# Latent attention with whole 64-dimension heads on neighbouring rows, and the rotary turn done by a constant product

## The edit

Each head's 64 rotary query dimensions now lie on 64 neighbouring rows, two heads to a tile, and the 64 rotary key dimensions lie twice in a single tile, once on each half of the rows. A score takes the half of both that belongs to its head. The swap of the halves with its sign, which the rotation needs, is a product with a constant 128x128 matrix; VectorE then forms x*cos + turned*sin. The down projection has seven lots. Buffers move and shrink with it.

```diff
+    put("turn", (r == c - 32) * (c // 32 % 2 == 1) - 1.0 * (r == c + 32) * (c // 32 % 2 == 0))
-    uq_cols = ... [halves(128, range(4 * j, 4 * j + 4), 192, o) for j in range(2) for o in (0, 32)])
+    uq_cols = ... [h * 192 + P + ar(HD) for h in range(8)])
-    down_cols = np.concatenate([ar(768), np.tile(768 + ar(32), 4), np.tile(800 + ar(32), 4)])
+    down_cols = np.concatenate([ar(768), np.tile(768 + ar(HD), 2)])
-        spread("down" if l == 0 else "qkv", 8, 2)
+        spread("down" if l == 0 else "qkv", 7 if l == 0 else 8, 2)
-            order += [("down", 8, 1), ...
+            order += [("down", 7, 1), ...
 # TensorE
+            def turned(key, event, src):
+                pe.wait_ge(*done(*event))
+                pe.wait_ge(*bank_free(key))
+                mm(bank_of(key)[:, 0:SEQ], cst("turn"), src, start=True, stop=True).then_inc(*mark("filled", key))
 # behind the two norm sums
+                turned(("tk", 0, 0), ("mla_down", 6), b2["KA"][:, 0, 0:SEQ])
 # behind the key projection, ahead of the value projection
+                for i in range(4):
+                    turned(("tm", i), ("mla_qr", i), b2["QR"][:, i, 0:SEQ])
 # scores of a head
+                    p, i = slice(HD * (h % 2), HD * (h % 2) + HD), h // 2
+                    KA, KR = b2["KA"][p, 0, :], b2["KR"][p, 0, :]
                         mm(bank, b2["QN"][:, h, q], b2["KN"][:, h, :], start=True, stop=False)
-                        for ab in range(2):
-                            kz = b2["KZ"][:, 2 * (h % 4) + ab, :]
-                            mm(bank[:, 0:SEQ], b2["QX"][:, 2 * (h // 4) + ab, q], kz[:, 0:SEQ], ...)
-                            last = mm(bank[:, SEQ:BOTH], b2["QR"][:, 2 * (h // 4) + ab, q], kz[:, SEQ:BOTH], ...)
+                        mm(bank[:, 0:SEQ], b2["QX"][p, i, q], KR, start=False, stop=False)
+                        mm(bank[:, SEQ:BOTH], b2["QR"][p, i, q], KA[:, SEQ:BOTH], start=False, stop=True)...
 # context queries
-                        for ab in range(2):
-                            last = mm(bank[:, 0:CTX], b2["QR"][:, 2 * (h // 4) + ab, q], b2["KZ"][...], ...)
+                        mm(bank[:, 0:CTX], b2["QR"][p, i, q], KA[:, SEQ:BOTH], start=False, stop=True)...
 # VectorE
+            def turn(dst, src, key, a, b):
+                v.wait_ge(*done("filled", key))
+                TTN(a, src, cst("cos2"), ALU.mult)
+                TTN(b, bank_of(key)[:, 0:SEQ], cst("sin2"), ALU.mult).then_inc(*freed(key))
+                v.wait_ge(*done("free", key))
+                return TTN(dst, a, b, ALU.add)
-                rope_keys(KAB, HF[:, 0:2, :], b2["KZ"], HF[:, 2:6, :], "mla_kz")
+                turn(b2["KR"][:, 0, :], b2["KA"][:, 0, 0:SEQ], ("tk", 0, 0), ...).then_inc(*mark("mla_kr", 0))
+                v.wait_ge(*done("mla_kr", 0))
                 for t in range(6):
                     ...  # query and key norms into CQ
-                for j in range(2):
-                    ins = rope(b2["QX"][:, 2 * j:2 * j + 2, :], b2["QR"][:, 2 * j:2 * j + 2, 0:SEQ], ...)
+                for i in range(4):
+                    turn(b2["QX"][:, i, :], b2["QR"][:, i, 0:SEQ], ("tm", i), ...).then_inc(*mark("mla_qx", i))
```

More of the change, by code:

```diff
@@ L69 @@
 _at = 0
-for _name, _w in (("ident", P), ("ones", P), ("heads64", P), ("mask_low", P), ("mask_up", P), ("chunk_up", P), ("tri_up", P),
+for _name, _w in (("ident", P), ("ones", P), ("heads64", P), ("turn", P), ("mask_low", P), ("mask_up", P), ("chunk_up", P), ("tri_up", P),
                   ("cos2", SEQ), ("sin2", SEQ),
@@ L149, in stage_table @@
         if l == 0:
-            order += [("down", 8, 1), ("uq", 6, 0), ("ukv", 4, 0), ("mlao", 8, 1)]
+            order += [("down", 7, 1), ("uq", 6, 0), ("ukv", 4, 0), ("mlao", 8, 1)]
         else:
@@ L289, in build @@
         GT = sb("GT", [P, 12, SEQ])
-        ARENA = 24100
+        ARENA = 23600
         arena_at = place["at"]
@@ L367, in hid_of @@
             return (HIDHI1, HIDLO1, S1) if first(tag) else (HIDHI, HIDLO, S)
-        b2 = carve([("QN", MLA_H, BOTH), ("QR", 4, BOTH), ("QX", 4, SEQ), ("KN", MLA_H, BOTH), ("KZ", 8, BOTH),
+        b2 = carve([("QN", MLA_H, BOTH), ("QR", 4, BOTH), ("QX", 4, SEQ), ("KN", MLA_H, BOTH), ("KA", 1, BOTH), ("KR", 1, SEQ), ("TMP", 4, SEQ),
                     ("VM", 4, 1024), ("CQ", 6, BOTH), ("PTX", 4, SEQ), ("PTC", 2, SEQ), ("NM", 1, 8), ("RS", 1, 8), ("RC", 1, 8)])
@@ L373, in build @@
         b2.update({k: v for k, v in carve([("SQ2", 6, BOTH)], n).items() if k != "end"})
-        n += MLA_H * BOTH + 8 * BOTH
+        n += MLA_H * BOTH + BOTH + 5 * SEQ
         b2.update({k: v for k, v in carve([("RM", 2, BOTH)], n).items() if k != "end"})
@@ L879, in mla_pe @@
                     plan.event["filled", ("lot", "ukv", 2 + half)] = plan.event["filled", key]
-                pe.wait_ge(*done("mla_kz", 3))
-                pe.wait_ge(*done("mla_qx", 1))
+                pe.wait_ge(*done("mla_kr", 0))
+                pe.wait_ge(*done("mla_qx", 3))
                 pe.wait_ge(*done("mla_v", (3, 1)))
@@ L890, in scores @@
                         mm(bank, b2["QN"][:, h, q], b2["KN"][:, h, :], start=True, stop=False)
-                        for ab in range(2):
-                            kz = b2["KZ"][:, 2 * (h % 4) + ab, :]
[L893 to L896, removed]
+                        mm(bank[:, 0:SEQ], b2["QX"][p, i, q], KR, start=False, stop=False)
+                        mm(bank[:, SEQ:BOTH], b2["QR"][p, i, q], KA[:, SEQ:BOTH], start=False, stop=True).then_inc(*mark("filled", ("ms", h, qt)))
                     for qt in range(2):
@@ L901, in scores @@
                         mm(bank[:, 0:CTX], b2["QN"][:, h, q], b2["KN"][:, h, SEQ:BOTH], start=True, stop=False)
-                        for ab in range(2):
-                            last = mm(bank[:, 0:CTX], b2["QR"][:, 2 * (h // 4) + ab, q],
-                                      b2["KZ"][:, 2 * (h % 4) + ab, SEQ:BOTH], start=False, stop=(ab == 1))
-                        last.then_inc(*mark("filled", ("ms", h, 2 + qt)))
+                        mm(bank[:, 0:CTX], b2["QR"][p, i, q], KA[:, SEQ:BOTH], start=False, stop=True).then_inc(*mark("filled", ("ms", h, 2 + qt)))
                 def transposes(h):
@@ L1223, in mla_act @@
             def mla_act():
-                for t in range(8):
+                for t in range(7):
                     key = ("down", t)
                     act.wait_ge(*lot_done("down", t))
[L1227 to L1231, removed]
+                    dst = b2["CQ"][:, t, :] if t < 6 else b2["KA"][:, 0, :]
+                    A(dst, bank_of(key), ACT.Copy).then_inc(*freed(key, "mla_down", t))
+                    if t + SLOTS < 7:
                         split_ahead("down", t)
@@ L1801, in rope_keys @@
                     TS(kz[:, 2 * j:2 * j + 2, :], kr, quarter[:, j:j + 1], None, ALU.mult).then_inc(*mark(name, j))
+            def turn(dst, src, key, a, b):
[4 more added lines that the diff above has]
+                return TTN(dst, a, b, ALU.add)
             def mla_dve():
-                KAB = b2["QX"].rearrange("p a b -> p (a b)").rearrange("p (a b) -> p a b", a=2)
-                for k in range(SLOTS):
+                for k in range(7 - SLOTS):
                     split_ahead("down", k)
-                v.wait_ge(*done("mla_down", 7))
-                rope_keys(KAB, HF[:, 0:2, :], b2["KZ"], HF[:, 2:6, :], "mla_kz")
+                turn(b2["KR"][:, 0, :], b2["KA"][:, 0, 0:SEQ], ("tk", 0, 0), b2["TMP"][:, 0, :], b2["TMP"][:, 1, :]).then_inc(*mark("mla_kr", 0))
+                v.wait_ge(*done("mla_kr", 0))
                 for t in range(6):
@@ L1813, in mla_dve @@
                     STT(b2["CQ"][:, t, :], b2["CQ"][:, t, :], g, b2["RM"][:, t // 4, :], ALU.mult, ALU.mult).then_inc(*mark("mla_c", t))
-                for j in range(2):
[L1815 to L1819, removed]
+                for i in range(4):
+                    turn(b2["QX"][:, i, :], b2["QR"][:, i, 0:SEQ], ("tm", i), b2["TMP"][:, 2 * (i % 2), :],
+                         b2["TMP"][:, 2 * (i % 2) + 1, :]).then_inc(*mark("mla_qx", i))
+                    v.wait_ge(*done("mla_qx", i))
                 def maxima(h):
@@ L2026 @@
     uq_cols = np.concatenate([h * 192 + ar(P) for h in range(8)]
-                             + [halves(128, range(4 * j, 4 * j + 4), 192, o) for j in range(2) for o in (0, 32)])
+                              + [h * 192 + P + ar(HD) for h in range(8)])
     ukv = g["mla_w_ukv_2"][0]
```

## The computation

```python
def project(h):
    d = h @ w_down                                   # 512 | 256 | 64
    cq = rms_norm_2(d[..., :512], q_norm)
    ckv = rms_norm_2(d[..., 512:768], kv_norm)
    k_rope = d[..., 768:]
    q = (cq @ w_uq).reshape(B, N, 8, 192)...         # 128 plain, 64 rotary
    kv = (ckv @ w_ukv)...
qr_x_rot = apply_rope(qr_x, cos, sin)                # sequence tokens only
kr_x_rot = apply_rope(kr_x, cos, sin)
scores(qn, qr, kn, kr) = (qn @ kn.T + qr @ kr.T) * scale
# a sequence query: softmax over scores(rotated q, sequence keys) and
# scores(unrotated q, context keys) together; a context query: context keys only
```

## Where the time went without the edit

| | |
|---|---|
| median of three runs | 2862.05 us |
| profiled execution: its own time, and its span | 2864.3 us, 2862.5 us |
| TensorE busy over the span | 2715.0 us (95%) |
| VectorE, ScalarE busy | 1645.2 us (57%), 1133.2 us (40%) |
| chain that ended last, by engine | PE 91%, DVE 4%, ACT 3%, issue 2%, DMA 1% |
| first scores of two successive heads, in the chain | at 1580.33 us and 1591.99 us |

### One profiled run, no edit

How to read it: one execution, slowest core, us unless ns; L and a number is a source line. 1 busy time by engine, 2 the same in 40 slices (tenths; PEclk the granted TensorE clock), 3 DMA queues, 4 the chain that set the end, 5 groups by cost and what they waited for, 6 DMA issues and landing times.

```text
span 2862.5 us, 39149 instructions
## 1 busy us (share of the span) xinstructions
PE 2715.0 (95%) x16098; PEld 2372.7 (83%) x16098; DVE 1645.2 (57%) x2699; ACT 1133.2 (40%) x1743; POOL 0.3 (0%) x5
## 2 busy tenths in 40 slices
PE   7999899899989989999899989999989999899898
PEld 6999899899979978888664868888868888778898
DVE  6656777665567765555541555555555444655654
ACT  6464444545544442222232432222232222345443
POOL 0000000000000000000000000000000000000000
PEclk9999999999999989999999999999999999999999
DMA  5443577444347744444411024445434444311554
GB/s 187 170 139 112 169 228 225 158 148 148 111 169 226 224 154 155 148 137 153 143 53 66 30 74 132 141 146 153 149 103 146 141 154 144 128 38 45 177 175 135
DMA packets 114049, 403.22 MB, mean 141 GB/s; under 512 B 12368, under 2 KB 15568, under 8 KB 113744
## 3 DMA queue, kind: packets, MB, share of 16 engines
q1 hardware_dynamic: 113872, 400.72, 43.5%
HBM read 399.63 MB, written 1.05 MB: 140 GB/s over the span
## 4 chain that ended last, share of the span: by engine, by line
PE 91%; DVE 4%; ACT 3%; issue 2%; DMA 1%; SPq 0%; DVEq 0%; ACTq 0%
PE psum L533 26%; PE psum L534 25%; PE psum L535 25%; PE psum L829 2%; PE psum L856 1%; PE psum L956 1%; PE psum L964 1%; ACT whi L1034 1%; ACT L1062 1%; DVE wlo L1411 1%; PE psum L529 0%; PE psum L922 0%; PE psum L890 0%; PE psum L903 0%; PE psum L894 0%
## 5 line engine op out<-in xcount | busy, mean ns | idle before, releaser
L533 PE MATMUL psum<-HHI,whi 128*128 128x256 f32 (+1 forms) x3456 | 1126.4, 326 | 60.1 <-DVE HLO L1477 32.7
L534 PE MATMUL psum<-HLO,whi 128*128 128x256 f32 (+1 forms) x3456 | 1117.0, 323 | 0.0
L535 PE MATMUL psum<-HHI,wlo 128*128 128x256 f32 (+1 forms) x3456 | 1116.0, 323 | 0.0
L1411 DVE TENSOR_TENSOR wlo<-wring,whi 128x1024 fp32r<-128x1024 f32 x590 | 707.6, 1222 | 392.5 <-ACT whi L1034 390.0
L1034 ACT ACTIVATE whi<-wring 128x1024 fp32r<-128x1024 f32 x590 | 607.0, 1054 | 466.6 <-PE psum L535 442.8
L533 PEld LDWEIGHTS psum<-HHI,whi 128*128 128x128 f32 x3456 | 668.8, 194 | 126.6 <-issue 65.9
L534 PEld LDWEIGHTS psum<-HLO,whi 128*128 128x128 f32 x3456 | 669.1, 194 | 49.0 <-issue 1.4
L535 PEld LDWEIGHTS psum<-HHI,wlo 128*128 128x128 f32 x3456 | 668.4, 193 | 47.9
L533 PE MATMUL psum<-HIDHI,whi 128*128 128x256 f32 (+1 forms) x1056 | 357.2, 338 | 0.0
L534 PE MATMUL psum<-HIDLO,whi 128*128 128x256 f32 (+1 forms) x1056 | 357.2, 338 | 0.0
L535 PE MATMUL psum<-HIDHI,wlo 128*128 128x256 f32 (+1 forms) x1056 | 357.2, 338 | 0.0
(11 more groups left out here) (279 smaller groups left out, 2021.1 us busy)
## 6 DMA issues: line engine op xcount, KB each, us to landing
wring<-ffn_in SPq DMA_DIRECT2D x264, 512.0 KB, 4.2
wring<-mod_w SPq DMA_DIRECT2D x144, 512.0 KB, 4.3
wring<-ffn_out SPq DMA_DIRECT2D x96, 448.0 KB, 3.5
wring<-w_proj SPq DMA_DIRECT2D x66, 512.0 KB, 3.4
wring<-w_gate SPq DMA_DIRECT2D x64, 512.0 KB, 3.7
wring<-ffn_out SPq DMA_DIRECT2D x48, 512.0 KB, 4.0
wring<-w_up SPq DMA_DIRECT2D x20, 512.0 KB, 3.3
wring<-w_out SPq DMA_DIRECT2D x16, 512.0 KB, 3.5
```

Source lines behind the costliest of these rows:

```text
L533: mm(out_, w[0], a[0], start=start, stop=False)
L534: mm(out_, w[0], a[1], start=False, stop=False)
L535: return mm(out_, w[1], a[0], start=False, stop=stop)
L1411: TTN(wlo[:, i, :], wring[:, raw_slot(tag, k), :], whi[:, i, :].bitcast(F32), ALU.subtract).then_inc(sem("weights_lo"), 1)
```

## Forecast, written ahead of the run

TensorE was taken to set the pace in the latent attention: 2862.05 - 5.4 (down lot) - 20.6 (head products) + 1.7 (turning products) + 1.2 (key's turn) + 1.5 (split weight lots) = 2840.5 us, range 2835 to 2848.

## Measured

New time over old: 0.9972, so close to no change.

The changed kernel takes 2854.36 us (median of ten runs, 2853.3 to 2856.7) against 2862.57 us for the kernel before, measured beside it: a ratio of 0.9972 with a 95% interval of 0.9962 to 0.9982. That is 8.2 us faster, where 22 were forecast. The profiled execution took 2853.45 us, its span is 2851.7 us; that of the kernel before took 2864.3 us.

The account below looks back on a forecast made before the run.

Parts of the forecast that it names:

- The step that failed: Score and context tiles: six fewer 0.43 us products per head, 64 rows assumed as long as 128, save 20.6 us.
- The eighth lot of the down projection: Down projection: one lot fewer saves 5.44 us of TensorE time.
- four turning products: Between the key and value projections: four added products of 0.43 us cost 1.7 us.
- The key's turn ahead of the query norms: Before the query projection: VectorE's query norms queue behind the key's turn, adding 1.2 us to the path.
- The allowance of 1.5 us: Around the fifth head: ScalarE and VectorE also split four weight lots; 1.5 us added as an estimate.
- The rival named in the prediction: Attention heads: half-height products lose TensorE's full clock, doubling eight 9.1 us heads, ending near 2913 us; slower given 0.02.

## Looking back

### Why the prediction was wrong

The direction was right and the size was not: 2840.5 us were forecast, 2835 to 2848, and the kernel took 2854.36.

**The step that failed: a product over 64 rows costs what one over 128 costs, so dropping six products of 0.43 us per head saves 20.6 us.** The six products did go, and a 64-row product by itself does take 0.43 us. What was left out is the order. The main cause of the missing gain is the passage between products of 128 and of 64 rows: whichever way it goes, the next product takes 0.2 us longer. The changed kernel makes eight passages in a steady head, and its eight heads fell by 8.38 us, from 96.65 to 88.27, instead of 20.6. The missing 12.3 us over 63 passages (in the first head a wait hides the eighth) are 0.195 us each. With the products reordered so that a steady head has four passages, it took 9.86 us instead of 10.64 and the kernel 2846.05 us; with all rotary products over 128 rows, against key copies padded with zeros, a head took 9.07 us and the kernel 2840.61 us. Eight, four and no passages give 10.64, 9.86 and 9.07 us: a straight line of 0.196 us per passage.

In the traces the weights of the next product are loaded while the product before it still runs, as long as both have the same number of rows (0.43 us ahead of a product of the padded kernel); at a passage the load starts only with the product, and its 0.18 us lie open. The Trainium skill says under "TensorEngine Tiling (Array Packing)", Tiling Modes, Key Properties, that a change of the tiling mode, as opposed to a mere change of the tile, drains TensorE. If a passage is such a change, which no run here shows by itself, this trace agrees and puts 0.2 us beside it. Whether the 0.2 us are the open load, such a drain, or both, no run here separates. The Trainium skill's page "TensorE: Matmul & The Clock Gate", in the closing table (Why this matters for your kernels), has a single product of 32 rows take the same time as one of 128. For 64 rows the same holds here, 0.43 us for both, as long as the product before has the same number of rows.

**The eighth lot of the down projection saved, 5.4 us, and four turning products, 1.7 us: right.** The stretches measured 5.51 and 1.73 us.

**The key's turn ahead of the query norms, 1.2 us: right in kind, too large.** The stretch from the norm sums to the first query product grew by 0.74 us, from 8.93 to 9.67; the three VectorE operations took 1.25 us with their waits, where 1.6 had been put. With the key turned behind the norms the stretch was back at 8.93 us.

**The allowance of 1.5 us for the four weight lots that are split around the fifth head: not in the changed kernel.** No row had given its size. The heads of the changed kernel were long enough to hide the split. It came up, at 1.1 us, in the kernel with 128-row rotary products, whose heads take the 9.07 us that had been assumed; in the reordered kernel one head behind this split took 10.14 us instead of 9.86.

**What the sum did not have: the clock ahead of the query projection.** The profile of the changed kernel has a granted clock of 0.50 of the full one, the lower level of 1.2 GHz, for the first 6 us of that projection, which took 44.52 us instead of 41.47. With TensorE kept busy on constants during the pause before it, the clock stayed at 1.00 and the projection took 41.47 us. The loss is not steady: 42.85, 42.87 and 43.16 us in the profiles of the reordered kernel, the padded one and the one with the key turned late. Why the pause of 3.8 us in the kernel before went by without a fall stays open: shortening the changed kernel's pause from 4.1 to 3.34 us did not prevent it. The rival named in the prediction, a clock that falls through the whole attention, did not come about; in the changed kernel the stage of the heads ran at 1.00. The clock did fall there for some us in the profiles of the reordered kernel and of the one with the key turned late, behind the wait for the first head's softmax weights.

From the forecast of -21.6 us: +12.3 for the passages, +3.05 for the clock, -0.5 for the key's turn and -1.5 for the split give -8.2 us, near the 8.38 us by which the profile has the stretch from the down projection to the last head shorter. The passages are the steady part of it. That the 8.2 us between the medians come out the same is partly luck, since the clock's loss changes from profile to profile and the two profiled executions differ by 10.85 us.

### What to carry to other kernels

Before halving the contraction of small products, count how often the stream of products changes between full and half rows: here each passage cost 0.2 us, nearly half of a 256-column fp32 product (0.43 us), and three fifths of the products' gain went back. Put products of one height behind one another, or pad the operand with zeros where that costs only a few copies off the path; the padded form kept the 9.07 us of a steady head and gave 1.1 us back in one place, where the heads became too short to hide a weight split. And when a change shifts a pause of TensorE, read the granted clock of the stage behind it, since work that the change never touched can run slower there.

### What was not expected of the hardware

A passage between products of 128 and of 64 rows costs the same 0.2 us in both directions and for each of the products that were seen behind it: 1.05 against 0.86 us for 512 columns, 0.63 against 0.43 for 256, 1.92 against 1.73 for four products of 256. And pauses of TensorE of much the same length, 3.8 us in the kernel before, 4.1 in the changed one, 3.34 with the key turned late, left the granted clock at 1.00, 0.50 and 0.70 over about the first 6 us of the projection behind them, and the same 4.1 us left 0.77 and 0.76 in the profiles of the reordered and the padded kernel. Even behind a wait of 1.3 to 1.4 us in the first head the clock was at 0.77 and 0.57 for 4 us in two profiles, and at 1.00 in the others.
